# Opening of a diffusion layer kernel: modulation weights column by column, v by slices, the prompt's gate branch in the second group

## What was changed

- The modulation weights lie in memory by columns: each of the eight pieces now holds all 1,024 rows of 128 shift and 128 scale columns, so shift and scale of one slice of 128 channels are complete after one piece (`mod`, `modx`). The slice of `hT` follows at once (`h`), and then the four v products of that slice (`vk`), on the four banks of v. The weights of v come in four quarters between the pieces.
- The four token tiles of group 0 are loaded first, before all modulation weights.
- VectorE casts both halves of u, ScalarE the weights of v; the ga weights are cast behind a new step `wqr`, which is the scaling of the query's rotary weights taken out of `wprep` and put ahead of `ckr`.
- The gb products of group 0 (four banks, 32 products) move from the end of group 0 into group 1, behind u. The multiplication by their gate moves to `pvu`.
- `vr`, `wprep` and the normalisation of group 1's tokens (`xrs`) stand earlier in group 0. Two products of ga begin with the first half of their weights.

```diff
-CAST_V = (("v", 0), ("u", 0), ("ck", 0), ("ga", 0), ("ga", 1), ("gb", 0))
-CAST_A = (("v", 1), ("u", 1), ("ck", 1), ("gb", 1))
+CAST_V = (("u", 0), ("u", 1), ("ck", 0), ("ga", 0), ("ga", 1), ("gb", 0))
+CAST_A = (("ck", 1), ("gb", 1))
+ADA_PLACE = (2, 3, 4, 5, 6, 2, 3, 4)
...
         out = [("v", 0, t) for t in range(4)] + [("u", 0, h) for h in range(4)] + [("ck", 0, t) for t in range(4)]
-        out += [("ckr", 0), ("ga", 0, 0), ("ga", 0, 1), ("ga", 0, 2), ("ga", 0, 3), ("wprep",), ("ctq", 0), ("vr", 0)]
-        out += [("xsq", 1, 0), ("xsq", 1, 1), ("ctk", 0), ("q", 0, 0), ("q", 0, 1), ("qr", 0, 0), ("q", 0, 2)]
-        out += [("xsq", 1, 2), ("xsq", 1, 3), ("q", 0, 3), ("qr", 0, 1)] + [("mix", 0, t) for t in range(4)] + [("xrs", 1)]
+        out += [("wqr",), ("ckr", 0), ("vr", 0), ("ga", 0, 0), ("ga", 0, 1), ("wprep",), ("ga", 0, 2), ("ga", 0, 3)]
+        out += [("ctq", 0), ("xsq", 1, 0), ("xsq", 1, 1), ("ctk", 0), ("q", 0, 0), ("q", 0, 1), ("qr", 0, 0)]
+        out += [("q", 0, 2), ("xsq", 1, 2), ("xsq", 1, 3), ("q", 0, 3), ("qr", 0, 1), ("xrs", 1)]
+        out += [("mix", 0, t) for t in range(4)]
         out += [("ps", p, c, hh) for p in range(2) for c in range(2) for hh in range(2)]
-        out += [("trk", 1, q) for q in range(4)] + [("gb", 0, h) for h in range(4)]
+        out += [("trk", 1, q) for q in range(4)]
         return out
     out = []
     for t in range(4):
@@ -57,6 +59,8 @@
     out += [("u", g, h) for h in range(4)]
     if g == 2:
         out.append(("cache",))
+    if g == 1:
+        out += [("gb", 0, h) for h in range(4)]
     out += [("ctq", g), ("ga", g, 0), ("ctk", g), ("ga", g, 1)]
     if g == 1:
         out += [("pvu", p, hh) for p in range(2) for hh in range(2)]
@@ -67,9 +71,13 @@
     return [s for s in out if nxt or s[0] != "trk"]
 
 
-PLAN_A = [("mod", kc) for kc in range(8)] + [("modx",)] + [("trk", 0, q) for q in range(4)]
-PLAN_A.insert(0, ("xst", 0, 0))
-PLAN_A.insert(5, ("xst", 0, 1))
+PLAN_A = [("xst", 0), ("trk", 0, 0), ("trk", 0, 1), ("mod", 0)]
+for _c in range(8):
+    if _c < 7:
+        PLAN_A.append(("mod", _c + 1))
+    PLAN_A += [("modx", _c), ("h", _c), ("vk", _c)]
+    if _c in (1, 3):
+        PLAN_A.append(("trk", 0, (_c + 3) // 2))
 for _g in range(NG):
...
-        win_st = {"v": (ada_st[0], ada_st[1]), "u": (ada_st[2], ada_st[3]), "ck": (ada_st[4], ada_st[5]),
+        win_st = {"u": (ada_st[2], ada_st[3]), "ck": (ada_st[4], ada_st[5]),
                   "ga": (ada_st[6], ada_st[7]), "gb": (ada_st[4], ada_st[5])}
...
+        xfirst = [ada_st[7][:, 0:D], ada_st[7][:, D:2 * D]]
+        win_v = [ada_st[p // 2][:, (p % 2) * D:(p % 2 + 1) * D] for p in range(4)]
...
+                bank = {}
                 for half in range(2):
                     pe.wait_ge(*cast_done(key, half))
-                    for i in range(4):
+                    for i in range(count):
+                        if half == 0:
+                            bank[i] = open_f((key, 0, i))
                         for kc in range(4 * half, 4 * half + 4):
...
+                    c = step[1]
+                    if c == 0:
+                        pe.wait_ge(v_scf, 1)
+                    if c >= 2:
+                        pe.wait_ge(v_mod, c - 1)
+                    bank = banks[5 * (c % 2)]
+                    for half in range(2):
+                        pe.wait_ge(*((v_mc, c + 1) if half == 0 else (p_mc, c + 1)))
+                        for k in range(4 * half, 4 * half + 4):
+                            for i in range(2):
+                                ins = pe.matmul(bank[:, c * 4 + 2 * i:c * 4 + 2 * i + 2],
+                                                lhsT=ada_b[c % 2][:, (2 * k + i) * 128:(2 * k + i + 1) * 128],
+                                                rhs=sc_b[:, k * 2:k * 2 + 2], start=(c < 2 and k == 0 and i == 0),
+                                                stop=(k == 7), skip_group_check=True)
+                    ins.then_inc(e_ada, 1)
+                elif kind == "vk":
                     kc = step[1]
-                    if kc == 0:
-                        pe.wait_ge(v_scf, 1)
-                    pe.wait_ge(v_mc, kc + 1)
-                    pe.wait_ge(p_mc, kc + 1)
-                    for c in range(16):
-                        ins = pe.matmul(banks[0][:, c * 2:c * 2 + 2],
-                                        lhsT=ada_b[kc % 2][:, c * 128:(c + 1) * 128],
-                                        rhs=sc_b[:, kc * 2:kc * 2 + 2], start=(kc == 0 and c == 0),
-                                        stop=(kc == 7), skip_group_check=True)
-                    ins.then_inc(e_ada, 1)
+                    pe.wait_ge(a_wv, kc // 2 + 1)
+                    pe.wait_ge(*h_done(kc))
+                    for t in range(4):
+                        ins = pe.matmul(fbank(("v", 0, t)), lhsT=hT[0][:, kc * 512 + t * 128:kc * 512 + (t + 1) * 128],
+                                        rhs=w_in["v"][:, kc * 512:(kc + 1) * 512], start=(kc == 0), stop=(kc == 7))
+                        if kc == 7:
+                            ins.then_inc(F_full, 1)
...
+                    for n in range(4):
                         act.wait_ge(*x_landed(n))
-                        if g > 0:
-                            act.wait_ge(T_full, tfull(("trk", g - 1, 3)))
-                        ins = act.activation(out=xn[t][:], in_=x_tile(n), func=AF.Square, scale=1.0 / 32.0,
+                        ins = act.activation(out=xn[n][:], in_=x_tile(n), func=AF.Square, scale=1.0 / 32.0,
                                              accum_out=ss[:, n:n + 1])
                     chained(ins)
-                    rstd(4 * g + 2 * half, 2, a_rx)
+                    rstd(0, 4, a_rx)
...
+                elif kind == "vk" and step[1] % 2 == 0:
+                    p = step[1] // 2
+                    act.wait_ge(d_wv[p], 16)
+                    act.activation(out=w_in["v"][:, p * 1024:(p + 1) * 1024], in_=win_v[p],
+                                   func=AF.Copy).then_inc(a_wv, 1)
+                elif kind == "h" and step[1] % 4 >= 2:
+                    kc = step[1]
+                    tb = tbank[TB.T[("trk", 0, kc // 2)] % 2]
+                    act.wait_ge(T_full, tfull(("trk", 0, kc // 2)))
+                    act.wait_ge(v_mod, kc + 1)
+                    act.activation(out=hT[0][:, kc * 512:(kc + 1) * 512],
+                                   in_=tb[:, (kc % 2) * 512:(kc % 2) * 512 + 512], func=AF.Identity,
+                                   scale=g1T[:, 8 + kc:9 + kc], bias=shT[:, 8 + kc:9 + kc]).then_inc(
+                                       h_done(kc)[0], 1)
...
-                    if g == 0 and t == 0:
-                        cast("v")
-                    if g == 0 and t == 2:
-                        cast("u")
...
                 elif kind == "modx":
-                    step = ("mod",)
-                    dve.wait_ge(e_ada, 8)
-                    dve.wait_ge(d_small, 48)
-                    pmv = fbank(step)[:, 0:32].rearrange("p (c j) -> p c j", j=2)
-                    for j in range(2):
-                        dve.scalar_tensor_tensor(out=tmp16[:, j * 8:(j + 1) * 8], in0=pmv[:, 8:16, j], scalar=1.0,
-                                                 in1=b_adaT[:, 8:16], op0=ALU.add, op1=ALU.add)
-                        ins = dve.tensor_tensor(out=shT[:, j * 8:(j + 1) * 8], in0=pmv[:, 0:8, j],
-                                                in1=b_adaT[:, 0:8], op=ALU.add)
-                    ins.then_inc(fdone(step)[0], 1)
-                    dve.wait_ge(*fdone(step))
-                    for j in range(2):
-                        ins = dve.tensor_tensor(out=g1T[:, j * 8:(j + 1) * 8], in0=tmp16[:, j * 8:(j + 1) * 8],
-                                                in1=norm_gT[:, 0:8], op=ALU.mult)
-                    ins.then_inc(v_mod, 1)
-                    dve.wait_ge(v_mod, 1)
-                elif kind == "trk" and step[2] % 2 == 0:
+                    c = step[1]
+                    if c == 0:
+                        dve.wait_ge(d_small, 48)
+                        chained(dve.scalar_tensor_tensor(out=tmp16[:, 0:8], in0=b_adaT[:, 8:16], scalar=1.0,
+                                                         in1=norm_gT[:, :], op0=ALU.add, op1=ALU.mult))
+                    dve.wait_ge(e_ada, c + 1)
+                    pm = banks[5 * (c % 2)]
+                    ins = dve.tensor_scalar(out=shT[:, :].rearrange("p (j k) -> p j k", k=8)[:, :, c],
+                                            in0=pm[:, 4 * c:4 * c + 2], scalar1=b_adaT[:, c:c + 1], scalar2=None,
+                                            op0=ALU.add)
+                    if c == 7:
+                        ins.then_inc(fdone(("mod",))[0], 1)
+                    dve.tensor_scalar(out=g1T[:, :].rearrange("p (j k) -> p j k", k=8)[:, :, c],
+                                      in0=pm[:, 4 * c + 2:4 * c + 4], scalar1=norm_gT[:, c:c + 1],
```

(144 more changed lines are left out.)

15 lines of the change are left out of this document (1 added, 14 removed).

## What the kernel has to compute

```
def _front(x, cond, norm_g, w_ada, b_ada, w_in, w_s, b_s, g_v, q_norm_g, w_uq, kv_norm_g):
    mod = jax.nn.silu(cond) @ w_ada + b_ada
    shift, scale, gate = jnp.split(mod[:, None, :], 3, axis=-1)
    h = _rmsnorm(x, norm_g) * (1 + scale) + shift
    u, v, g_a, c_q, c_kv, k_rope, g_b = _split_in(h @ w_in)
    a_out = _chunk_mlp(u, v, w_s, b_s, g_v) * jax.nn.silu(g_a)
    q = (_rmsnorm(c_q, q_norm_g) @ w_uq).reshape(B, L, MLA_HEADS, QK_NOPE + QK_ROPE)
    ckv = _rmsnorm(c_kv, kv_norm_g)
    return gate, a_out, g_b, q[..., :QK_NOPE], q[..., QK_NOPE:], ckv, k_rope

def _back(x, gate, a_out, attn, g_b, w_o):
    y = jnp.concatenate([a_out, attn * jax.nn.silu(g_b)], axis=-1) @ w_o
    return x + gate * y
```

## Baseline

| what | value |
|---|---|
| time, median of 3 runs (lowest to highest) | 591.22 us (590.83 to 592.0) |
| profiled execution | 594.73 us |
| span of its slowest core (all eight: 589.2 to 593.1) | 593.1 us |
| busy in the span: PE, DVE, ACT, POOL | 88%, 68%, 63%, 12% |
| DMA over the span | 63.90 MB, mean 108 GB/s |

### Profiler output for the unedited kernel

How to read it: one execution, slowest core, us unless ns; L and a number is a source line. 1 busy time by engine, 2 the same in 40 slices (tenths; PEclk the granted TensorE clock), 3 DMA queues, 4 the chain that set the end, 5 groups by cost and what they waited for, 6 DMA issues and landing times.

```text
span 593.1 us, 11850 instructions; the slowest of 8 cores (589.2 to 593.1 us)
## 1 busy us (share of the span) xinstructions
PE 519.8 (88%) x3722; PEld 255.4 (43%) x3754; DVE 405.9 (68%) x548; ACT 376.3 (63%) x596; POOL 74.0 (12%) x71
## 2 busy tenths in 40 slices
PE   0138968989999999999999999999999999999894
PEld 0133434534544544544444444444444444544442
DVE  2233496196547637627686899998879696987956
ACT  3105666785494495465565766778777786867665
POOL 1342610350060060061000000000000000000000
PEclk9999977999999999999999999999999999999999
DMA  8999974042103100005693216120312222040424
GB/s 226 331 323 336 344 166 142 2 133 36 20 5 138 19 1 1 2 0 73 111 220 131 72 37 212 44 102 2 129 51 73 72 73 72 28 158 30 142 73 178
DMA packets 20058, 63.90 MB, mean 108 GB/s; under 512 B 4512, under 2 KB 5408, under 8 KB 17952
## 3 DMA queue, kind: packets, MB, share of 16 engines
q1 hardware_dynamic: 15264, 57.11, 28.6%
q0 software_dynamic: 4736, 6.03, 7.3%
HBM read 58.29 MB, written 10.88 MB: 117 GB/s over the span
## 4 chain that ended last, share of the span: by engine, by line
PE 68%; DVE 9%; issue 7%; ACT 7%; DMA 5%; POOL 2%; SPq 0%; DVEq 0%; ACTq 0%; POOLq 0%
PE p_A L685 14%; PE p_M L685 9%; PE p_A L484 9%; PE p_O L685 8%; PE p_O L484 4%; DMA s_sgb<-w_ada 4%; DVE s_accD L1531 3%; PE p_A L493 2%; PE p_M L537 2%; POOL s_sga L1610 2%; ACT s_PT L1101 2%; DVE s_xn L1190 2%; PE p_A L474 2%; ACT s_hT L959 1%; PE p_O L786 1%
## 5 line engine op out<-in xcount | busy, mean ns | idle before, releaser
L1101 ACT ACTIVATE s_PT<-p_A 128x1024 bf16<-128x1024 f32 x160 | 162.9, 1023 | 60.3 <-PE p_A L686 46.2
L1531 DVE TENSOR_TENSOR s_accD<-s_accD,s_PT 128x1024 f32<-128x1024 f32 x126 | 154.1, 1223 | 9.8 <-DVE s_accD L1527 0.5
L685 PE MATMUL p_A<-s_QpT,s_ckvT 64*128 64x512 bf16 x320 | 117.0, 377 | 3.3 <-ACT s_PT L1101 1.6
L686 PE MATMUL p_A<-s_QpT,s_ckvT 64*128 64x512 bf16 x320 | 117.5, 379 | 0.0
L685 PEld LDWEIGHTS p_A<-s_QpT,s_ckvT 64*128 64x128 bf16 x320 | 29.7, 93 | 60.5 <-issue 50.3
L1264 DVE TENSOR_REDUCE s_ss<-s_sga 128x4 f32<-128x512 f32 x20 | 13.6, 685 | 55.0 <-POOL s_sga L1610 55.0
L685 PE MATMUL p_O<-s_PT,s_ckv_tok 64*128 64x512 bf16 x160 | 48.3, 378 | 0.7 <-DVE s_yres L1500 0.4
L686 PE MATMUL p_O<-s_PT,s_ckv_tok 64*128 64x512 bf16 x160 | 48.4, 379 | 0.0
L686 PE MATMUL p_A<-s_QrR,s_KrT 64*128 64x512 bf16 x128 | 48.3, 377 | 0.0
L685 PE MATMUL p_A<-s_QrR,s_KrT 64*128 64x512 bf16 x128 | 48.1, 376 | 0.0
L685 PE MATMUL p_M<-s_PT,s_ckv_tok 64*128 64x512 bf16 x156 | 46.8, 376 | 0.2
(11 more groups left out here) (359 smaller groups left out, 1200.4 us busy)
## 6 DMA issues: line engine op xcount, KB each, us to landing
s_xres<-xs SPq DMA_DIRECT2D x15, 512.0 KB, 3.7
ys<-s_yres SPq DMA_DIRECT2D x12, 512.0 KB, 2.7
s_xin<-xs SPq DMA_DIRECT2D x8, 512.0 KB, 5.4
s_wo_st<-w_o SPq DMA_DIRECT2D x8, 512.0 KB, 4.2
s_xin<-xp SPq DMA_DIRECT2D x4, 512.0 KB, 8.9
s_QpT<-w_ada SPq DMA_DIRECT2D x2, 1024.0 KB, 11.6
s_aout<-w_ada SPq DMA_DIRECT2D x2, 1024.0 KB, 16.6
s_sgb<-w_ada SPq DMA_DIRECT2D x2, 1024.0 KB, 21.5
```

The costliest lines, as they stand in the source:

```text
L685: pe.matmul(out_lo, lhsT=lhs_lo, rhs=rhs_lo, start=start, stop=stop, skip_group_check=True)
L686: return pe.matmul(out_hi, lhsT=lhs_hi, rhs=rhs_hi, start=start, stop=stop, skip_group_check=True)
L1101: act.activation(out=PT[U % NPT][:, :], in_=psA[U % 2][:, :], func=AF.Exp).then_inc(a_exp, 1)
L1531: dve.tensor_tensor(out=ad[:, :], in0=ad[:, :], in1=PT[U % NPT][:, :], op=ALU.add).then_inc(v_acc, 1)
```

## A guess before measuring

The prediction took the opening to be bound by the DMA queue at 319 to 338 GB/s. It summed 12 - 2 + 1 = 11 us, kept to the end, and gave 580 us, between 574 and 587.

## Measured

The edit cost 2.1% of the run time.

The changed kernel takes 604.33 us (603.74 to 604.77, 4 runs) where the kernel before takes 591.61 us: the ratio is 1.0213, with a 95% interval of 1.0193 to 1.0234. It is 12.7 us slower; 580 us had been forecast. All ratios compare fast runs alone, each with runs of the kernel before that were taken beside them, so they are not exactly the quotients of the medians printed here.

What follows compares the result with a forecast made beforehand.

Steps and rivals of the forecast that it cites:

- v finished 12 us sooner: Opening: with loads reordered, v leaves near 44 us instead of 56.3, 12 us off the path.
- 2 us lost to a lower clock: Opening, u products: u perhaps longer at the slow 0.445 us per product, against 0.26 us later; can cost 2 us.
- 1 us won by work taken forward on VectorE: VectorE, 75 to 90 us: rotary scaling and xrs taken forward save 1 to 2 us of its chain; 1 in the sum.
- only moved and priced at nothing: gb products, about 8 us from 101.16: only moved to group 1, where TensorE is nearly full; no gain.
- the load: Opening's DMA queue: 12 MB at 330 GB/s end near 39 us; u weights, 2 MB more, land by about 46 us.
- the ck chain and q move with it: Behind u in group 0: u starts some 11 us earlier, and the ck chain and q (84.14) move with it.
- a way to a slower kernel, near 595 us: VectorE behind ga weights holds ck to its old time, gb lengthens full group 1 by part of 8 us; slower: 0.06.

Runs made afterwards that it cites:

- the opening alone: Changed kernel with xrs behind mix, gb at the end of group 0 and its multiplication in prs again: 593.65 us beside 591.54, ratio 1.0036.

## Looking back

### Why the prediction was wrong

The forecast was 580 us, 11 us less than before: v finished 12 us sooner, 2 us lost to a lower clock, 1 us won by work taken forward on VectorE. Measured were 604.33 us against 591.61.

**The main cause of the slowdown is the new order of two steps on VectorE.** The normalisation of group 1's tokens (xrs) was put ahead of the emptying of mix. VectorE then waits for ScalarE's statistics (2.57 us idle on the slowest core) and scales four tiles, while four finished PSUM banks stand full and the prompt scores behind them can't start. With that order put back alone, the kernel took 599.98 us and the ratio to the kernel before fell from 1.0213 to 1.0102, which is 6.6 us (some 5 us by the medians); with the order put into the kernel before, and nothing else, it took 597.47 us instead of 592.21. The prediction counted this step, together with the scaling of the rotary weights, as a gain of 1 to 2 us: it saw work moved forward on a busy engine, and not what then had to wait behind it.

**The gb products, taken as only moved and priced at nothing, cost about 3 us in group 1.** They are 7.6 us of work, but in their old place they filled part of TensorE's wait for the slices of `hT` of group 1. Without them the first v product of group 1 came only 5.4 to 5.7 us earlier, and group 1 grew by 8.4 to 9.5 us from there to its first q product. So that q product came 3.0 us later where the order on VectorE was put back (143.4 us against 140.4 with gb put back as well) and 3.8 us later where it was not (149.0 against 145.2), as means over the eight cores. The time followed in one pair, 599.98 us against 596.48. In the other it did not, 604.33 us against 604.45: there the mean of the cores fell by 2.9 us when gb was put back, but the slowest core did not, for a reason that stays open.

**The multiplication by the gate, moved into the emptying of the pvu banks, costs about 2 us.** The prediction didn't price it. With xrs and gb put back the kernel took 596.48 us; with the multiplication put back too, 593.65, and three waits of TensorE of 0.47 to 0.70 us, seen on one core, were gone. From the first q product of group 1 to the end, the four kernels with the multiplication in pvu took 451.6 to 452.1 us as means over the cores, and the four with it in its old place 449.7 to 450.3.

**The opening gave nothing, where 11 us were expected.** Two terms failed.

- The first is the load. The sum took 319 to 338 GB/s from two stretches of one core and let v finish near 44 us and u start near 45. Over the first 60 us the cores moved 295 GB/s before and 293 after, as means over the eight. The last weights of u, expected near 46 us, landed at 54.5 on average, later than the 51.9 of before. v finished at 50.9 us, 4.4 us sooner than before and not 12, and u started at 52.6 instead of 55.4.
- The second is that "the ck chain and q move with it". The weights of ck and ga come in the same queue behind the same tokens, modulation, v and u weights as before, and ga now also behind three loads of query weights. None of them landed earlier: the last of ck at 60.0 us against 58.8, the last of ga at 70.3 against 66.4, where the prediction had ga near 60. So 4.4 us at the end of v were 2.8 us at u and 0.9 us at q, no more than two executions with the same opening differ there (82.8 and 81.7). With the opening alone the kernel took 593.65 us beside 591.54, 2.1 us more. When half of the modulation load (4 MB) was left out, that kernel fell by 12.1 us: the bytes were the limit, not the order in which TensorE uses them.

The prediction named a way to a slower kernel, near 595 us: VectorE held in order behind the ga weights until the old time, and gb lengthening group 1. The second part came, with the 3 us above. The first was seen in part: with the opening alone the ck chain started straight behind the ga cast on five of eight cores, at 75.14 us on the slowest where it had been 73.62 before, and a core with a late ck chain ended late. That this makes up the 2.1 us of the opening was read from the trace; no run put the ga loads or casts alone back to their old place, so it stays open. Open too is what part the lower clock has.

Summed up by ratios: 0.36% opening, 0.32% multiplication in pvu, 0.34% gb in group 1, 1.11% the order on VectorE, which by their making add up to 2.13%. The shares of gb and the multiplication are smaller than the intervals that they are differences of, so for these two it is the times inside the traces that carry the claim.

### What to carry to other kernels

A step moved forward on an in-order engine delays everything that it overtakes: before moving one, look up what it waits for and which full buffers stand behind it, and move it only if its inputs are ready by then. Work moved out of a stretch shortens it only by what was not filling a wait there, and lengthens the stretch that it is moved to by all of it if that one is full. Where an opening streams weights through one queue at full rate, a new order of loads helps a step only as far as the last byte that this step needs comes earlier; count the bytes ahead of the second and third consumer too, at the rate that all cores show and not at one core's best. Extra work in front of a step that frees PSUM banks is paid by TensorE, even on an engine with free time.

### What the runs showed of the hardware

A VectorE cast of 128x2048 float32 to bfloat16 took 1.23 us while GpSimd was idle and 2.33 us beside GpSimd's products, and a GpSimd product that took 1.04 us alone took 2.02 beside the cast (first half of the u weights on core 0, before in the first line and after the change in the others):

```profile
49.28 1.23 DVE L1173 CAST s_w_in_u<-s_QrR 128x2048 bf16<-128x2048 f32 x1 [3.63 <-DMA s_QrR<-w_in_u]
...
54.03 2.33 DVE L1219 CAST s_w_in_u<-s_QrR 128x2048 bf16<-128x2048 f32 x1 [6.08 <-DMA s_QrR<-w_in_u]
...
52.84 1.04 POOL L1660 TENSOR_TENSOR s_sga<-s_vt 128x512 f32<-128x512 f32 x1 [4.75 <-ACT s_vt L1020]
54.02 1.26 POOL L1665 TENSOR_TENSOR s_vt<-s_vt,s_g_v_bc 128x512 f32<-128x512 f32 x1
55.24 2.02 POOL L1660 TENSOR_TENSOR s_sga<-s_vt 128x512 f32<-128x512 f32 x1
```

The cast, started at 54.03, ends 1.1 us after the product that had started 0.01 us ahead of it. The Trainium skill, page "SBUF — State Buffer", section "Who interferes with whom", says that a VectorE cast in a mode that uses both of its SBUF ports and a GpSimd instruction exclude each other: the one that issues first has the shared ports for the whole instruction, and the other is blocked. By these rows the trace agrees. The change moved the second u cast to VectorE too, and both into the time of GpSimd's v products.

On the slowest core after the change (core 0) TensorE was granted 0.61 and 0.50 of the clock between 30 and 60 us, the lower of its two levels for most of that time, where v products came in bursts of four with idle time between them, and 0.98 between 60 and 75 us, where it was busy for 14.89 of 15 us. The Trainium skill, page "TensorE: Matmul & The Clock Gate", Part 1, says that the clock is low by default and that activity raises it; these rows agree.

A granted clock of 1.00 early in these traces is no sign of the higher level. Core 1 of the same run reads 1.00 between 30 and 45 us, but its v products took as long there as those of core 0 (first line core 0, second line core 1):

```profile
39.42 1.44 PE L564 MATMUL p_A<-s_w_in_v,s_hT 128*128 128x512 bf16 x3 [1.15 <-ACT s_w_in_v L979]
38.75 1.44 PE L564 MATMUL p_A<-s_w_in_v,s_hT 128*128 128x512 bf16 x3 [1.29 <-ACT s_w_in_v L979]
```

The two cores differ later: twelve u products took 2.75 us on core 1 from 51.62 us on, and 4.01 us on core 0 from 58.17 us on. Core 1 ended at 596.6 us and core 0 at 603.2, but its u weights also landed 5 us earlier (48.6 us against 53.9), so these two traces don't show what the clock cost.
